# Start-up modulation fetched in one burst, three of its blocks summed on TensorE, and the other blocks spread over later stages

## The diff under test

- SP fetches a small part of the constants (identity, ones, eps), `c`, `b_mod` and `x`, then all eight first `w_mod` blocks without a wait, each into a slot of its own (`mwin`). The rest of the constants and the other tables follow, then the gate weights and the projection weights.
- Of the eight blocks, 1, 4 and 7 are summed by TensorE, 16 products of one column each with `cond` as the moving operand; VectorE sums the other five.
- The first norm's sum of squares is made by ScalarE from the untransposed `x` (four ACTIVATEs with `accum_out`); VectorE spreads the four columns on a diagonal and TensorE broadcasts it into bank 6, from where `norm(0)` reads it.
- `x` is transposed into four banks instead of two.
- Both gate rows come from one chain of 8 products of 16 columns; `rA`, `rB` have 16 partitions, and the spread of `rB` selects among 16 rows, with the first eight set to zero.
- The tables' transposes and the row product with the positions come behind the gate products; the angles stand on VectorE between the gate rows' first two operations and the rest of them; the sine is taken by ScalarE behind the spread rows' copies.
- Blocks 8 to 11 are drawn step by step into the last pair's walk (`rest_steps`), 12 to 19 stand in `o0`, 20 to 23 in MLP 0's units 2 to 5. Layer 1's first 16 stand in MLP 0 too (20 blocks there in all, one of them behind unit 15), four in `o1`, four in MLP 1. There are three more summing phases, in unit 9 of either MLP and behind the third norm's sums.

```diff
-LAYER0_REST, EARLY_BLOCKS = 16, 7
+LAYER0_REST, EARLY_BLOCKS = 12, 4
+VEC_BLOCKS, START_SUMS = (0, 2, 3, 5, 6), (1, 0, 4, 2, 3, 7, 5, 6)
+X_BANKS = (4, 5, 1, 2)
+LATE_BLOCKS = [(0, b) for b in range(20, 24)] + [(1, b) for b in range(24)]
+LATE_PHASE = {3: 3, 11: 4, 19: 5, 23: 6, 27: 7}
-MOD_UNITS = tuple(range(2, 15)) + (18, 20, 22)
+MOD_UNITS = tuple(range(2, 16)) + tuple(range(18, 30, 2))
...
+            for b in range(8):
+                sp.dma_start(mwin[b], wm[:, :, b * 256:(b + 1) * 256]).then_inc(mw_landed[b], 16)
+            sp.dma_start(cst[:, FIRST_CONST:], I["const"][:, FIRST_CONST:]).then_inc(tabs_landed, 16)
...
-            with sp.Fori(0, 4) as i:
-                for s in range(2):
-                    sp.wait_ge(mw_used, i * 2 + s + 1)
-                    sp.dma_start(mwring[:, s], wm[:, :, bass.ds(i * 512 + s * 256, 256)]).then_inc(mw_landed[s], 16)
...
+            pe.wait_ge(cond_ready, 1)
+            for b in START_SUMS:
+                if b in VEC_BLOCKS:
+                    n = VEC_BLOCKS.index(b)
+                    pe.wait_ge(mwsum_ready, n + 1)
+                    for j in range(2):
+                        m = mm(PS[:, 7, 2 * b + j:2 * b + j + 1], macc[:, (2 * n + j) * P:(2 * n + j + 1) * P], ones1[:])
+                else:
+                    pe.wait_ge(mw_landed[b], 16)
+                    for j in range(2):
+                        for k in range(KT):
+                            mm(PS[:, 7, 2 * b + j:2 * b + j + 1], mwin[b][:, k, j * P:(j + 1) * P], cond[:, k:k + 1],
+                               k == 0, k == KT - 1)
...
-            for j in range(2):
-                for k in range(KT):
-                    pe.wait_ge(h_ready, k + 1)
-                    m = mm(PS[0:8, j, :], gatew[:, k, j * 8:j * 8 + 8], hT[:, k], k == 0, k == KT - 1)
+            for k in range(KT):
+                pe.wait_ge(h_ready, k + 1)
+                m = mm(PS[0:16, 0, :], gatew[:, k], hT[:, k], k == 0, k == KT - 1)
+            m.then_inc(rows_out, 1)
+            pe.wait_ge(tabs_landed, 16 * 23)
...
-            mod_sums(macc2[:, EARLY_BLOCKS * 256:], 32 - 2 * EARLY_BLOCKS, 2, 5)
+            mod_sums(macc2[:, EARLY_BLOCKS * 256:], 2 * (LAYER0_REST - EARLY_BLOCKS), 2, 5)
             norm_sums(1)
             for u in range(UNITS):
+                if u == 9:
+                    mod_sums(macc1, 8, 3, 7)
                 if u == UNITS - 1:
-                    mod_sums(macc1, 32, 3, 7)
+                    pe.wait_ge(mod_ready, 4)
+                    mod_sums(macc1[:, 4 * 256:], 16, 4, 7)
                 unit(u)
-            pe.wait_ge(mod_ready, 4)
+            pe.wait_ge(mod_ready, 5)
             norm_sums(2)
+            mod_sums(macc1[:, 12 * 256:], 16, 5, 5)
...
+            dve.wait_ge(tabs_landed, 16 * 23)
+            do.tell(dve.tensor_copy(pos_f[0:1, :], pos_i[0:1, :]), rows_t, 1)
...
             def rotated_heads():
                 for h in range(4):
+                    yield from rest_steps(h, 1 if h == EARLY_BLOCKS - 1 else None)
                     rotated(h)
                     yield
```

More of the change, by code:

```diff
@@ L147, in build @@
         xtok = region(TT, D)
+        cursor[0] = 2 * KT * S
+        mwin = [region(KT, 256) for _ in range(8)]
         tabs = region(3, P)
@@ L1129, in rest_block, with rest_steps @@
                     do.tell(dve.tensor_copy(cond_t[:, 0], cond[:]), macc_ready, done)
[L1131 to L1134 removed]
+            def rest_steps(b, done=None):
+                w, o = mwring2[b % 2], macc2[:, b * 256:(b + 1) * 256]
+                dve.wait_ge(rest_landed[b % 2], 16 * (b // 2 + 1))
+                do(ts(o, w[:, 0], cond[:, 0:1], None, ALU.mult))
+                yield
+                for k in range(1, KT - 1):
+                    do(stt(o, w[:, k], cond[:, k:k + 1], o, ALU.mult, ALU.add))
+                    yield
+                do.tell(stt(o, w[:, KT - 1], cond[:, KT - 1:KT], o, ALU.mult, ALU.add), rest_used, b + 1)
@@ L1155, in _ @@
             do(ts(rC, rA, small8[:, 2:3], -1.0, ALU.mult, ALU.mult))
-            do(dve.tensor_tensor_scan(rA, reset[0:8, :], rC, 0.0, ALU.mult, ALU.add))
-            do.tell(ts(rB, rB, 0.5, 0.5, ALU.mult, ALU.add), rows_done, 1)
-            for b in range(3, EARLY_BLOCKS):
-                rest_block(b, 2 if b == EARLY_BLOCKS - 1 else None)
+            do(dve.tensor_tensor_scan(rA, reset[0:16, :], rC, 0.0, ALU.mult, ALU.add))
+            do(ts(rB, rB, 0.5, 0.5, ALU.mult, ALU.add))
+            do.tell(dve.memset(rB[0:8], 0.0), rows_done, 1)
             dve.wait_ge(gates_ready, 2)
@@ L1615, in norm @@
             def norm(idx):
-                act.preload_act_table_set(LN_TABLE)
-                for k in range(KT):
+                if idx:
+                    act.preload_act_table_set(LN_TABLE)
+                for k in range(KT if idx else 0):
                     j = DOWN_TILES[k] if idx == 2 else k
```

276 lines of the change are left out of this document (140 added, 136 removed).

## What the kernel has to compute

```
mod[l] = silu(c) @ w_mod[l] + b_mod[l]            # 1024 x 6144 per layer, 25 MB each
shift_a, scale_a, gate_a, shift_m, scale_m, gate_m = split(mod[l], 6)

# layer 0
h = rms_norm(x) * (1 + scale_a) + shift_a
proj = h @ w_in0                                   # q,k,v,z | a,b (8+8 columns) | latents
beta = sigmoid(b);  g = -exp(a_log) * softplus(a + dt_bias)
o_gdn = gated delta rule over chunks of 64 (8 heads); o_mla = attention (8 heads, rotary tables from positions)
x = x + gate_a * (concat(o_gdn, o_mla) @ w_out0)
x = x + gate_m * mlp(rms_norm(x) * (1 + scale_m) + shift_m)
# layer 1: the same frame round RWKV-7 time mixing (16 heads), then an MLP
```

## Baseline

| what | value |
|---|---|
| median of 3 runs | 2179.68 us (2176.84 to 2181.72) |
| the profiled execution's own time | 2182.18 us |
| its span | 2180.1 us |
| PE busy | 1956.9 us (90%) |
| PE weight loads | 1371.4 us (63%) |
| DVE busy | 1242.8 us (57%) |
| ACT busy | 516.8 us (24%) |
| chain that ended last | PE 76%, DVE 14%, ACT 6%, DMA 2%, issue 2% |

### One profiled run, no edit

The page is one execution under the profiler, slowest core; times in us unless marked ns, Lnnn a source line. Parts: engine busy times, 40 slices in busy tenths (PEclk is TensorE's granted clock), DMA queues, the critical chain, the costliest instruction groups (busy, mean ns, idle before and its releaser), DMA issues.

```text
span 2180.1 us, 38461 instructions
## 1 busy us (share of the span) xinstructions
PE 1956.9 (90%) x16253; PEld 1371.4 (63%) x16253; DVE 1242.8 (57%) x2202; ACT 516.8 (24%) x897; POOL 37.3 (2%) x48
## 2 busy tenths in 40 slices
PE   1988977977898999999779999999986889999998
PEld 1335645534446888888525666666665358888887
DVE  6665626325665888766373445545554564546663
ACT  1332123344303232000202222322331033330000
POOL 0000000000010000000000000000000100000000
PEclk7889988987999999999889999999987899999999
DMA  6431000001062555332101101001100513232322
GB/s 224 148 116 40 21 33 2 26 0 39 22 229 59 175 173 169 101 93 81 54 10 52 34 24 34 24 26 29 43 2 2 207 44 97 78 97 78 97 78 78
DMA packets 216707, 160.16 MB, mean 73 GB/s; under 512 B 11992, under 2 KB 205019, under 8 KB 216412
## 3 DMA queue, kind: packets, MB, share of 16 engines
...
...
HBM read 155.62 MB, written 2.10 MB: 72 GB/s over the span
## 4 chain that ended last, share of the span: by engine, by line
PE 76%; DVE 14%; ACT 6%; DMA 2%; issue 2%; SPq 0%; DVEq 0%; ACTq 0%
PE PS L502 76%; DMA arena<-in_w_mod_dram 2%; DVE arena L1526 2%; DVE arena L1121 1%; DVE arena L1065 1%; ACT hT L1631 1%; DVE arena L1169 1%; ACT arena L1811 1%; ACT arena L1825 1%; DVE arena L1182 0%; ACT L1613 0%; DVE hT L1115 0%; DVE soft L1361 0%; SPq L387 0%; DMA arena<-in_w_in_dram 0%
## 5 line engine op out<-in xcount | busy, mean ns | idle before, releaser
L502 PE MATMUL PS<-arena 64*64 64x64 f32 (+4 forms) x12472 | 1226.9, 282 | 115.7 <-DVE arena L1182 23.4
L502 PEld LDWEIGHTS PS<-arena 64*64 64x64 f32 (+1 forms) x12472 | 886.4, 152 | 481.2 <-issue 299.4
L502 PE MATMUL PS<-hT,arena 128*128 128x256 f32 (+2 forms) x1888 | 552.0, 447 | 29.1 <-ACT hT L1631 15.0
L502 PEld LDWEIGHTS PS<-hT,arena 128*128 128x128 f32 (+1 forms) x1888 | 355.8, 191 | 178.0 <-issue 116.2
L1446 DVE TENSOR_TENSOR arena<-arena,PS 128x256 f32<-128x256 f32 x280 | 117.8, 421 | 139.3 <-PE PS L502 134.1
L1121 DVE SCALAR_TENSOR_TENSOR arena<-arena,cond 128x256 f32<-128x256 f32 x240 | 116.3, 485 | 8.6
L502 PE MATMUL PS<-sq,cst 128*128 128x512 f32 x152 | 85.3, 676 | 36.1 <-ACT sq L1625 30.5
L1853 ACT ACTIVATE arena<-arena 128x256 f32<-128x256 f32 x128 | 53.3, 416 | 256.1 <-DVE arena L1446 255.9
L1839 ACT ACTIVATE arena<-PS 128x256 f32<-128x256 f32 x40 | 15.4, 384 | 387.9 <-PE PS L502 387.9
L1413 DVE TENSOR_TENSOR arena<-arena 128x512 f32<-128x512 f32 x64 | 44.3, 692 | 94.6 <-PE PS L502 88.4
L1182 DVE SCALAR_TENSOR_TENSOR arena<-arena,PS 128x64 f32<-128x64 f32 x84 | 23.5, 280 | 109.4 <-PE PS L502 108.1
...
## 6 DMA issues: line engine op xcount, KB each, us to landing
...
arena<-in_w_up_dram SPq DMA_DIRECT2D x128, 256.0 KB, 4.1
arena<-in_w_down_dram SPq DMA_DIRECT2D x128, 256.0 KB, 3.6
...
```

The source lines that it names most:

```text
L502: return pe.matmul(o, l, r, start=first, stop=last)
```

## On the chip

Run time went down by 1.7%.

| kernel | runs | median, us | lowest to highest |
|---|---|---|---|
| before, same chip | 4 | 2178.5 | 2176.84 to 2181.72 |
| changed | 4 | 2142.99 | 2142.48 to 2143.82 |

The ratio is 0.983, 95% interval 0.9813 to 0.9847. The forecast was 2137.4, range 2129 to 2149. The profiled execution of the changed kernel took 2142.68 us, span 2140.6, so the two profiles lie 39.5 us apart, against a forecast sum of 42.3. The two medians lie only 35.5 us apart, since the profiled execution before was 3.7 us above its median. The size was nearly right; the terms were less so, and that is what the rest is about.

What follows compares the result with a forecast made beforehand. TensorE carries three quarters of the chain of waits; VectorE's blocks bound the start. Terms -37.4 + 2.8 - 1.9 - 6.8 - 2.5 + 0.7 + 2.8 = -42.3 took the median 2179.7 to 2137.4 us, range 2129 to 2149.

Steps and rivals of the forecast that it cites:

- First norm: In the start, the first norm was to begin at 38.6 us instead of 71.47.
- The rate: In the start, x and eight w_mod blocks, 10.5 MB, were to come at 386 GB/s, the last landing at 32.2.
- The price of a record: TensorE's sums in the start were priced at 0.143 us a record, 4.6 us for block 7's 32 records.
- The sine: Before the long run of projections, ScalarE's sine and table load delay the copies that release TensorE: 1.28 + 0.63 us.
- Start in all: Up to the long run of projections, formerly at 118.27, the start was to save 38.5 + 0.8 - 1.9 = 37.4 us.
- Walk: The last pair's walk takes in four blocks, its last slots becoming 1.9, 1.4 and 2.1 us: +2.8, bounds 1 to 9.
- MLP 0: Sums -4.4, exposed block behind unit 15 +3.2, clock fall +1.3, extra mod_finish +0.6: sum +0.7 us.
- A: In the start, small tables late in SP's queue delay the CAST ahead of mod_finish: 3 to 6 us, 2142; chance 0.16.
- B: Blocks moved into the walk and unit 15 cost more, with clock falls at full price: 2146 to 2149; chance 0.12.
- C: 16-record sums leave the clock up and block 7 runs at the upper level: 6 to 7 us less, 2131; chance 0.10.
- D: Eight fetches in flight slow each other in the start, making the kernel slower than before; 2185 at 140 GB/s; chance 0.01.
- E's harmless half: SP holds few fetches in flight but the rate stays: 2137; only the slow half, 2160, has a chance, 0.03.

Runs made afterwards that it cites:

- e1: Changed kernel plus five extra 512-column products on TensorE while it waits for w_mod's block 4; 2151.36 us.
- e8: Changed kernel with w_mod's first eight blocks fetched as four of 512 columns (2 KB rows instead of 1 KB); 2143.12 us.
- e5: Changed kernel with ScalarE's sine ahead of the gate-row copies, and each copy pair waiting only for its own spread products; 2137.54 us.
- e2: e1 plus four such products ahead of block 7 and a 256-column product ahead of each group of blocks 4's and 7's sums; 2140.43 us.
- e4: Changed kernel with SP issuing w_mod block b only after block b-2 has landed, two in flight; 2138.85 us.
- e11: Changed kernel with three memsets on VectorE ahead of the first mod_finish, a pure delay of about 1.5 us; median of four 2141.54 us.
- e12: The same kernel as e4 timed again, against the changed kernel; four executions: 2141.48, 2142.80, 2143.92 and 2153.72 us.
- e3: Changed kernel with TensorE summing blocks 1, 3 and 5 and VectorE 0, 2, 4, 6 and 7; 2138.72 us.
- e7: Changed kernel with the 16 sums of MLP 0's last unit cut into eight in unit 22 and eight in unit 31; 2139.50 us.
- e9: Changed kernel with the edits of e3, e5 and e7, and unit 15's block moved behind unit 29; median 2129.73 us, ratio to before 0.979.

## Afterwards

### Why the forecast held, and where it did not

**First norm: forecast 38.6, measured 44.9.** This step failed, by 6.3 us, in two terms. (Its last terms, 37.9 and 0.6, add to 38.5, a slip of 0.1.)
- *The rate.* I took 386 GB/s from a stretch in which x's 4 KB rows were part of the traffic, for a stream of 1 KB rows. They come at 349; block 7 landed near 35.1 (e1) instead of 32.2. That is 2.9 us. The figure of the Trainium skill ("DMA: Bandwidth & Descriptors", Where 436 GB/s comes from) would have put it 2.1 us later, and so came nearer than my row; by e8's 384 to 391 it is not the limit that held the rate here.
- *The price of a record.* I took 0.143 us from a single microsecond's count of 7. A record at 1.2 GHz costs 0.214 (6.83 / 32). Of the 40 behind block 7's landing that makes 2.8 us, and block 4, which I had put into idle time at no cost, kept TensorE busy until it reached block 7, 0.5 us after its landing. It ran at a granted clock of 0.50, and e1, where it had 1.00, did the same sums in 3.63 us instead of 6.99. Longer rows at the same clock were in the earlier trace rows (36 records in 7.01 us, 0.195 each) and would have been the better source.

**Gate rows to projections: forecast 51.5, measured 57.19.** The 6.3 late, less 0.5: the gate products took 9.15 us (forecast 9.3), transposes and row product 1.5 (2.0). The 0.80 us wait is gone, with 2.1 us to spare instead of 1.4 (VectorE ends at 69.01, TensorE wants it at 71.12).

**The sine: +1.9 right.** 84.60 to 86.52 stands in the profile ahead of the copy that frees the bank, and e5 gave it back. I had priced it, but not asked whether ScalarE had room for it 20 us earlier.

**Start in all: -37.4 forecast, -31.0 measured.** Of the 6.4 us, 5.7 are there when the projections begin; the other 0.7 lie behind them, up to the long run (30.1 us against 28.3 before, where I had 1.1 more; other traces with the same code have 29.6 to 30.9, so this part may be chance).

**Walk: +2.8, measured 2.7.** VectorE's chain operations stand at 432.61, 434.49, 435.78 and 438.07, slots of 1.88, 1.29 and 2.29: 5.46 us for a forecast of 5.4. The slots are the test; that the whole stage also gave 2.7 is in part luck, since in the other traces the same stage took 348.6 to 352.1 us (351.1 here).

**Sums before attention: -1.9, measured -1.8.** Attention itself gave 1.4 back, in rows with the same instructions (stage table); the granted clock is 0.84 in the stretch 478.0 to 552.7 and was 0.86 in 508.0 to 581.4. I did not have this in the sum, and all other traces of the changed structure have it too (74.7 to 76.3 us against 73.3).

**`o0`: -6.8 forecast, -8.4 measured.** The wait is gone and the sums are at 3.73, as said; the squares take 7.75 and not 9.23, the upper clock that I had allowed only in `o1`. **`o1`: -2.5, measured -3.0**: 1.95 and 7.75.

**MLP 0: +0.7 forecast, +2.6 measured.** The wait ahead of unit 16 came out as worked out (4.44 less 1.22 is 3.2), but the clock behind it cost 2.6 (14.89 less 12.32), not 1.3. The sums gave 3.4, not 4.4: 1.8 added in unit 9, and 5.2 saved in unit 31, where the clock still fell. That fall is the part that comes and goes: with it the stage takes 433.4, without it 430.0 as in e2 and e4, where the same term would have read -0.8. The third norm's extra `mod_finish` and its sums are hidden in VectorE's wait. **MLP 1: +2.8 forecast, +1.8 measured**: the 16 records in unit 9 (1.84), no fall of the clock.

**What I had not in the sum: RWKV, -3.9.** No line of the diff touches it. Before and after, its last stretch:

```profile
1608.60:1698.00 89.40, 63.18 (x1301) 52.88 (x1301) 36.46 (x72) 18.94 (x23) 0.00 (x0) 0.79 0.01 2
...
1572.80:1659.70 86.90, 60.31 (x1301) 50.85 (x1301) 36.47 (x72) 18.94 (x23) 0.00 (x0) 0.83 0.01 2
```

The same 1301 records take 2.5 us less at a clock of 0.83 instead of 0.79. Whether the change earned it stays open. For chance: the profiled execution before lay 3.7 us above its median, and without these 3.9 us the profiles would be 35.6 apart, like the medians (35.5). Against: all 13 traces of the changed kernel and its variants took 673.5 to 675.7 us from RWKV's first product to MLP 1's, and the one trace before 681.5, of which `o1` explains 3.0. So e11 and e12 do not show it to be chance, and a second trace of the kernel before would have to.

The reading by terms is: 6.4 us short in the start, 1.6 and 0.5 better in `o0` and `o1`, 1.9 worse in MLP 0, 1.0 better in MLP 1, 1.4 worse in attention, and 3.9 better where nothing was forecast. That the profiles came within 2.8 us of the sum is thus partly luck: the unforecast RWKV term covers more than half of what the start lacked.

**The rivals.** A (queue's tail) was wrong as the bound, though the tables came later than the 36 to 37.5 that I had: the CAST waited until 40.33, since SP's eight issues held up its queue for 22.53 us, but TensorE ended later still; in e3 it is 0.5 us behind. B (moved blocks dearer) fell with the walk's 2.7. C (clocks hold) is half right: 16-record sums did leave the clock up (1.84 and 1.95), block 7 did not run at the upper level. D fell. E's harmless half is what happened as far as the rate goes: SP was still issuing the eighth fetch at 25 us and the rate never dipped; the price was the tables' late tail.

**Open.** Which part of the difference between e1 and the changed kernel is the clock's alone was read from marks, not tried. That the sums in halves keep the clock up rests on e7 and e9 only, and e2 and e4 did without. Why RWKV's last stretch ran at a lower clock before is not known. A kernel with one late block behind another unit of the first sixteen was not tried.
